# Two operands' transposes moved from TensorE to SyncE's DMAs, with five changes of order, in a transformer step on eight cores

## The chip, the cores and the metric

The kernel runs on the 8 cores of one Trainium2 chip, one and the same program on every core with its own eighth of the batch. A core has TensorE (PE in the profile), VectorE (DVE), ScalarE (ACT), GpSimd (POOL) and SyncE (SP), each with an instruction queue that it works off in order, and 16 DMA engines. The metric is the device time of the slowest core in microseconds (us); a version is timed in several runs and the median counts. Instructions of different engines are ordered by semaphores alone: an instruction waits at the head of its queue until a semaphore has reached a number, and everything behind it waits with it.

## The reference

One layer of a hybrid encoder, for 2048 prompt rows and 64 sample rows on each core (17 tiles: 16 of 128 rows and one of 64). In short:

```
h   = rmsnorm(x);  z = h @ w_in  -> q, k, v, u
a   = sliding-window attention(q, k, v)  with sinks and a shared relative bias
m   = trailing mean pools of u minus u, mapped per group
x1  = x  + rmsnorm(concat(a, m) @ w_out)
x2  = x1 + rmsnorm((silu(h2 @ w_gate) * (h2 @ w_up)) @ w_down),   h2 = rmsnorm(x1)
y   = x2 + sigmoid(x2 @ w_ple_gate) * (p @ w_ple)
```

D is 1024, the FFN is 2816 wide (22 chunks of 128), p has 256 columns. The last line is called the gate here: it needs x2 (128 x 1024) and p (128 x 256) of each tile with the columns on the partitions, which means transposed, as the stationary operand of its matmuls.

## The kernel before

The program has two parts. The first is a loop over 41 steps (`STEPS`), four steps for a slot of two row tiles. A step `n` does the scores of attention item `n` (64 query rows), the transposes and products of items 2 and 3 steps back (`LAG`), and pieces of the projections for the next slot, of the pool map for the slot before (`pool_map`, L464, at the first step of a slot), of w_out for tiles done (`w_out_rows`, L560, placed by `WO_AT`) and of norms. PSUM has 8 banks; the projections, pool maps and norm transposes take banks 3, 4 and 5 in turn (`ring`), w_out's rows 6 and 7 (`rows_ring`). Whoever takes a bank waits until its last user has been read out (`P.take`).

Before the loop stands a start: weights wA come in two halves by GpSimd's DMAs (L1450 and L1455), and the bias table is written to memory by ScalarE and read back in shifted rows, Hk and Hks (L977, L978), which PE multiplies into the bias (L695 to L701).

From the last steps of the loop on the second part runs, the FFN by six groups of tiles, (0,1,2), (3,4,5), (6,7,8), (9,10,11), (12,13), (14,15,16). For each group PE does 22 chunks, each the gate matmuls (L578) and the up matmuls (L585), into banks 0 and 1 or 2 and 3 in turn; ScalarE makes silu of the gate (L896), VectorE the product (L1215). Then come the down matmuls tile by tile (L601), with the norm transposes of the next group's tiles between them (`down_order`); VectorE adds the residual (`ffn_norm`, L1224 and L1228) and writes the next group's columns (`norm_cols`, L1088), in the same order.

The gate of a group's tiles runs between the chunks of the next group. The tables `PT_AT` and `PR_AT` say after which chunk the transposes and the rows of a tile are put. For tile t:
- ScalarE casts x2 to bf16 in `x2b` one chunk ahead (`ple_cast`, L943). It waits for VectorE's read of the tile before, since `sig_x2`, the tanh's output, lies on the bytes of `x2b` and `x2T`.
- PE transposes x2b in eight pieces (L622) and p in two (L613) into PSUM; ScalarE copies the first to `x2T` (L950), VectorE the second to `pT`, times 0.5 (L1254).
- PE multiplies pT with wpe (L663) and x2T with wpg (L670, 16 matmuls); ScalarE makes the tanh (L959), VectorE multiplies (L1261) and adds (L1264).
- SyncE stores y (`y_store`, L1550) and loads the x1 of tile t+3 into the buffer that is free when the store has landed (`xs_load`, L1545). GpSimd loads p two tiles ahead (`p_load`, L1445).

GpSimd also makes the rstd of all norms (L1376, L1379), the normalised probabilities and the window sums (L1407), in one queue.

The functions that the diff touches, with the line numbers of the profile:

Of the kernel before, what the change touches and what calls it, by code (L numbers as in the profile page):

```python
# [12 lines left out]
ALU = mybir.AluOpType  # L13
# [80 lines left out]
def build_program():  # L94
# [210 lines left out]
    def down_order(g):  # L305

        tiles, after = GROUPS[g], list(GROUPS[g + 1] if g < 5 else ())
        out = []
        for j, t in enumerate(tiles):
            now = after if j == len(tiles) - 1 else after[:1]  # L310
            out += [("norm", u) for u in now] + [("down", t)]
            after = after[len(now):]
        if g == 0:
            out = [("norm", 3), ("down", 0), ("down", 1), ("norm", 4), ("down", 2), ("norm", 5)]
        return out


    PT_AT = {g: {5 * j + 1 if g != 4 else 6 * j + 3: t for j, t in enumerate(GROUPS[g - 1])} for g in range(1, 6)}
    PR_AT = {g: {5 * j + 3 if g != 4 else 6 * j + 6: t for j, t in enumerate(GROUPS[g - 1])} for g in range(1, 6)}
# [9 lines left out]
    X1_SP = (0, 1, 2, 4, 5)  # L329
    HALF = 255  # L330

    P = PsumCounts()
    ring = itertools.cycle((3, 4, 5))
# [15 lines left out]
    with contextlib.ExitStack() as stack:  # L349
# [20 lines left out]
        ld_ck = sem("ld_ck"); ld_vsc = sem("ld_vsc"); ld_spx = sem("ld_spx"); st_kv = sem("st_kv")  # L370
# [26 lines left out]
        def tensor(pe):  # L397
# [208 lines left out]
            def p_rows_transposes(t):  # L606
                rows = rows_of(t)
                bank = 6 if t < 16 else 3
                for s, v in P.take(("p", t), bank, (d_pT, t + 1)):
                    pe.wait_ge(s, v)  # L610
# [5 lines left out]
            def ple_transposes(t):  # L616
                rows = rows_of(t)
                for s, v in P.take(("x2", t), 4, (a_x2T, t + 1)):
                    pe.wait_ge(s, v)
# [6 lines left out]
            def last_ple():  # L626

                rows = rows_of(16)
                for h in range(2):
                    for s, v in P.take(("x2h", h), 2 + h, (a_x2T, 17 + h)):  # L630
                        pe.wait_ge(s, v)
# [4 lines left out]
                for hf in range(2):  # L636
                    for s, v in P.take(("pe", 16, hf), hf, (d_y, 17 + hf)):
                        pe.wait_ge(s, v)
                    pe.wait_ge(d_pT, 17)
# [3 lines left out]
                for h in range(2):  # L643
                    pe.wait_ge(a_x2T, 17 + h)
# [9 lines left out]
            def ple_rows(t):  # L654
# [3 lines left out]
                for hf in range(2):  # L658
                    for s, v in P.take(("pe", t, hf), 6 + hf, (d_y, t + 1)):
                        pe.wait_ge(s, v)  # L660
                    pe.wait_ge(d_pT, t + 1)
# [3 lines left out]
                pe.wait_ge(a_x2T, t + 1)  # L665
# [21 lines left out]
            for z in z_of(0, 4, 1):  # L687
                proj(0, z)
# [13 lines left out]
            for z in z_of(0, 3):  # L702
                proj(0, z)
            for n in range(STEPS):
# [15 lines left out]
                for c in GU_AT.get(n, ((), ()))[0]:  # L720
                    gate_up(0, c)
                if 1 <= i < 9 and cc == 0:
                    pool_map(i - 1)
                if 0 <= n - LAG < NITEM:
                    p_transposes(n - LAG)
# [6 lines left out]
                if n in WO_AT and WO_AT[n] < 16:  # L732
                    w_out_rows(WO_AT[n])
# [13 lines left out]
            for g in range(6):  # L747
                for c in range(EARLY if g == 0 else 0, NFC):
                    gate_up(g, c)
                    if c in PT_AT[g]:  # L750
# [35 lines left out]
        def scalar(act):  # L786
# [192 lines left out]
            for z in z_of(0, 4, 1):  # L979
# [3 lines left out]
            for z in z_of(0, 3):  # L983
                qk_copy(0, z)
# [40 lines left out]
            for g in range(6):  # L1025
# [3 lines left out]
                for c in range(EARLY if g == 0 else 0, NFC):  # L1029
# [3 lines left out]
                    if c in PT_AT[g]:  # L1033
# [33 lines left out]
        def vector(dve):  # L1067
# [189 lines left out]
            def ple_add(t):  # L1257
# [6 lines left out]
                dve.tensor_tensor(out=xs2[t % 3][0:rows, :], in0=PQ[3][0:rows, :], in1=xs2[t % 3][0:rows, :], op=ALU.add).then_inc(d_y, 1)  # L1264
# [72 lines left out]
            for g in range(6):  # L1337
                for c in range(EARLY if g == 0 else 0, NFC):
                    times_up(g, c)
                    if c in PT_AT[g]:  # L1340
# [22 lines left out]
        def gpsimd(pool):  # L1363
# [77 lines left out]
            def p_load(t):  # L1441
                if t > 1:
# [11 lines left out]
            pool.wait_ge(ld_wA[0], 16)  # L1454
            pool.dma_start(out=wA[:, :, 640:1280], in_=w_in_v[:, :, 640:1280]).then_inc(ld_wA[1], 16)  # L1455
# [3 lines left out]
            for n in range(STEPS):  # L1459
# [17 lines left out]
                if n in HB2_AT:  # L1477
                    rstd("n2", HB2_AT[n])
# [39 lines left out]
        def sync(sp):  # L1518
# [27 lines left out]

            def y_store(t):
# [117 lines left out]
```

## Time and profile before

| | us |
|---|---|
| median of 3 runs | 853.12 (852.87 to 855.34) |
| the profiled execution | 852.36 |
| its span on the slowest core | 850.6 |
| spans of the 8 cores | 841.7 to 850.6 |
| PE busy | 793.0 (93% of the span) |
| DVE, ACT, POOL busy | 347.2, 305.3, 211.0 |

The profile is of one execution. Times are from the start of the span on the slowest core. Busy times of PE are those of its instructions on the clock; its matmuls overlap, so neighbours in a list can end after the next one has started, and the chain of waits, in which each piece ends where the next begins, is the better list for adding up.

### The profile page before, as it was taken

How to read it: one execution, taken by the hardware profiler on the slowest of the kernel's cores; microseconds unless marked ns; L12 is line 12 of the kernel's file. 1: busy time of each engine (PE TensorE's matmuls, PEld its weight loads, DVE VectorE, ACT ScalarE, POOL GpSimd, SP SyncE). 2: the span in 40 equal slices, each digit the busy share in tenths (PEclk: the TensorE clock that was granted, in tenths of full speed). 3: DMA queues.
4: the chain of work that ended last, by engine and by line, in shares of the span. 5: the costliest groups of instructions: out<-in, count | busy, mean ns of one | idle time of the engine just before them, and what ended most of it. 6: DMA issues, size and time to landing. Idle time of an engine off the chain costs nothing.

```text
span 850.6 us, 13533 instructions; the slowest of 8 cores (841.7 to 850.6 us)
## 1 busy us (share of the span) xinstructions
PE 793.0 (93%) x5296; PEld 479.8 (56%) x5296; DVE 347.2 (41%) x765; ACT 305.3 (36%) x750; POOL 211.0 (25%) x278
## 2 busy tenths in 40 slices
PE   3689999989889999799999999999999999999997
PEld 2467666655545555355554555555554678466643
DVE  3374777775564531413223422232222324242125
ACT  1375777776443231222321333123230224131123
POOL 2175676655441121300131002310030103100010
PEclk9798999999999999999999999999999999999999
DMA  8899799932139889531220122101120013111001
GB/s 158 167 210 188 148 210 211 228 127 83 75 81 185 194 158 217 97 62 53 78 100 1 42 67 75 50 1 57 53 89 12 4 53 102 39 33 61 1 2 62
DMA packets 38511, 81.55 MB, mean 96 GB/s; under 512 B 3816, under 2 KB 20074, under 8 KB 38449
## 3 DMA queue, kind: packets, MB, share of 16 engines
q0 software_dynamic: 22800, 32.02, 23.4%
q1 hardware_dynamic: 14641, 48.03, 16.5%
q10 hardware_dynamic: 1008, 0.65, 0.4%
q8 instruction: 42, 0.69, 0.3%
q14 instruction: 20, 0.16, 0.1%
HBM read 89.01 MB, written 17.66 MB: 125 GB/s over the span
## 4 chain that ended last, share of the span: by engine, by line
PE 55%; DVE 1%; issue 1%; POOL 0%; ACT 0%; ACTq 0%; DVEq 0%
PE PS L601 16%; PE PS L585 15%; PE PS L578 15%; PE PS L670 6%; PE PS L663 2%; PE PS L622 1%; PE PS L405 1%; PE PS L650 0%; DVE PS L1224 0%; PE PS L613 0%; DVE PS L1245 0%; DVE xn L1228 0%; POOL stats L1379 0%; DVE xn L1247 0%; ACT sig_hb L933 0%
## 5 line engine op out<-in xcount | busy, mean ns | idle before, releaser
L578 PE MATMUL PS<-hT,wg 128*128 128x384 bf16 (+2 forms) x1056 | 180.5, 314 | 5.9 <-DVE hT L1088 5.9
L585 PE MATMUL PS<-hT,wu 128*128 128x384 bf16 (+2 forms) x1056 | 179.6, 313 | 0.8 <-DVE actT L1215 0.8
L578 PEld LDWEIGHTS PS<-hT,wg 128*128 128x128 bf16 x1056 | 102.3, 98 | 61.5 <-DVE hT L1088 6.0
L585 PEld LDWEIGHTS PS<-hT,wu 128*128 128x128 bf16 x1056 | 103.5, 98 | 55.7 <-DVE actT L1215 1.0
L1215 DVE TENSOR_TENSOR actT<-PS,sg 128x384 bf16<-128x384 f32 (+2 forms) x116 | 60.1, 518 | 163.4 <-PE PS L585 148.7
L896 ACT ACTIVATE sg<-PS 128x384 f32<-128x384 f32 (+2 forms) x116 | 53.3, 459 | 143.8 <-PE PS L578 113.9
L422 PE MATMUL PS<-hT,wA 128*128 128x256 bf16 (+1 forms) x576 | 76.4, 289 | 5.9 <-DVE uTs L1128 2.9
L1376 POOL TENSOR_SCALAR stats<-stats 128x1 f32<-128x1 f32 (+1 forms) x50 | 12.2, 245 | 275.1 <-ACT hb L802 123.7
L1224 DVE SCALAR_TENSOR_TENSOR PS<-PS,stats,gb 128x1024 f32<-128x1024 f32 x16 | 20.7, 1291 | 128.0 <-POOL stats L1379 128.0
L1420 POOL TENSOR_TENSOR Pn<-Sb,stats 128x768 bf16<-128x768 f32 (+3 forms) x36 | 47.5, 1318 | 98.4 <-DVE stats L1178 90.9
L422 PEld LDWEIGHTS PS<-hT,wA 128*128 128x128 bf16 x576 | 57.8, 102 | 17.3 <-issue 3.6
L601 PE MATMUL PS<-wd_b,actT 128*128 128x512 bf16 (+1 forms) x272 | 64.3, 379 | 0.0
L601 PE MATMUL PS<-wd_c,actT 128*128 128x512 bf16 (+1 forms) x272 | 63.8, 379 | 0.0
L874 ACT ACTIVATE Sb<-Sb,stats 128x193 f32<-128x193 f32 (+3 forms) x132 | 57.5, 442 | 6.8 <-DVE stats L1164 5.2
L670 PE MATMUL PS<-wpg,x2T 128*128 128x512 bf16 x256 | 57.9, 379 | 0.0
L1445 POOL DMA_DIRECT2D pbf<-p_p x16 | 9.0, 566 | 189.3 <-PE PS L613 189.3
L906 ACT ACTIVATE x2b<-PS 128x1024 bf16<-128x1024 f32 x14 | 14.3, 1024 | 115.2 <-PE PS L601 93.5
L601 PE MATMUL PS<-wd_a,actT 128*128 128x512 bf16 (+1 forms) x204 | 49.6, 379 | 0.0
L1164 DVE CUSTOM_DVE_ANT_0 Sb<-PS,bias 128x193 f32<-128x193 f32 x120 | 35.4, 351 | 24.5 <-PE PS L480 24.4
L1261 DVE SCALAR_TENSOR_TENSOR PS<-sig_x,PS 128x1024 f32<-128x1024 f32 x14 | 17.2, 1229 | 67.8 <-ACT sig_x L959 67.8
L601 PEld LDWEIGHTS PS<-wd_b,actT 128*128 128x128 bf16 (+1 forms) x272 | 26.8, 99 | 31.9
L601 PEld LDWEIGHTS PS<-wd_c,actT 128*128 128x128 bf16 (+1 forms) x272 | 26.8, 99 | 31.9
(170 smaller groups left out, 1021.8 us busy)
## 6 DMA issues: line engine op xcount, KB each, us to landing
xn<-x_p SPq DMA_DIRECT2D x16, 512.0 KB, 7.7
xr<-x_p SPq DMA_DIRECT2D x16, 512.0 KB, 6.1
sc_x<-xr SPq DMA_DIRECT2D x16, 512.0 KB, 7.3
xn<-sc_x SPq DMA_DIRECT2D x16, 512.0 KB, 4.4
xn<-sc_x POOLq DMA_DIRECT2D x11, 512.0 KB, 3.7
y_p<-xn SPq DMA_DIRECT2D x11, 512.0 KB, 2.8
wg<-w_gate POOLq DMA_DIRECT2D x4, 1024.0 KB, 15.0
wu<-w_up POOLq DMA_DIRECT2D x4, 1024.0 KB, 21.1
```

The lines of the kernel that those rows point to most:

```text
L422: m = pe.matmul(PF[bank][:, j * n:(j + 1) * n], wA[:, k, wc:wc + 128], hT[s % 2][:, k, 0:n], start=(k == 0), stop=(k == 7))
L578: m = pe.matmul(PF[gbank][:, 0:n], wg[blk][:, k, cc:cc + 128], hT2[:, k, 0:n], start=(k == 0), stop=(k == 7))
L585: m = pe.matmul(PF[ubank][:, 0:n], wu[blk][:, k, cc:cc + 128], hT2[:, k, 0:n], start=(k == 0), stop=(k == 7))
L601: m = pe.matmul(PF[bank + hf][0:rows, :], actT[:, c, j * 128:j * 128 + rows], wd(c)[:, hf * 512:(hf + 1) * 512], start=(c == 0), stop=(c = ...
L670: m = pe.matmul(PF[4 + hf][0:rows, :], x2T[:, k, 0:rows], wpg[:, k, hf * 512:(hf + 1) * 512], start=(k == 0), stop=(k == 7))
L874: act.activation(out=Sb[a % 2][:, pi, 0:1 + nk], in_=Sb[a % 2][:, pi, 0:1 + nk], func=AF.Exp, bias=stats[:, c0 + pi:c0 + pi + 1], scale=1. ...
L896: act.activation(out=sg[:, 0:GN[g]], in_=PF[b][:, 0:GN[g]], func=AF.Silu).then_inc(a_sg, 1)
L1164: dve.tensor_tensor_reduce(out=sb_[:, pi, 0:1 + nk], in0=src, in1=add, scale=-1.0, scalar=3.0e38, op0=ALU.add, op1=ALU.min, accum_out=stat ...
L1215: dve.tensor_tensor(out=actT[:, c, 0:n], in0=PF[P.bank(uk)][:, 0:n], in1=sg[:, 0:n], op=ALU.mult).then_inc(d_act, 1)
L1224: dve.scalar_tensor_tensor(out=pq[0:rows, :], in0=pq[0:rows, :], scalar=stats[0:rows, c + 4:c + 5], in1=gb[0:rows, :], op0=ALU.mult, op1=A ...
L1261: dve.scalar_tensor_tensor(out=PQ[3][0:rows, :], in0=sig(t)[0:rows, :], scalar=1.0, in1=PQ[3][0:rows, :], op0=ALU.add, op1=ALU.mult).then_ ...
L1420: pool.tensor_tensor(out=Pn[a % 2][:, 0:np_, k0:k0 + nk], in0=Sb[a % 2][:, 0:np_, 1:1 + nk], in1=stats[:, c0 + 8:c0 + 8 + np_].unsqueeze(2 ...
```

## The change

The five orders:
- At the start PE does all projections of slot 0 that it has weights for before the bias, the second half of wA is not asked for until the bias rows have landed, and the first 25 users of the ring have five banks.
- At the first step of a slot the rows of w_out, where there are some, come first, then the attention's transposes, then the pool map.
- GpSimd's rstd of the second norm comes ahead of the window sums.
- In the first FFN group the norm transposes of tile 5 come ahead of the second half of tile 2's down matmuls, and the first half of those moves ahead of them as well.
- The gate's rows stand one chunk later in groups 2, 3 and 5 (`PR_AT`), and in group 4 the cast and transposes stand one chunk earlier (`PT_AT`).

For tiles 0 to 13 (`DMA_T` = 14) the transposes of x2 and p are DMAs of SyncE, from x2b to x2T and from the loaded p to pT, in place of PE's transposes and of the copies out of PSUM. The factor 0.5 on p moves to VectorE's last addition. Tiles 14 to 16 stay as they were.

```diff
-            out = [("norm", 3), ("down", 0), ("down", 1), ("norm", 4), ("down", 2), ("norm", 5)]
+            out = [("norm", 3), ("down", 0), ("down", 1), ("norm", 4), ("norm", 5), ("down", 2)]
...
-    PT_AT = {g: {5 * j + 1 if g != 4 else 6 * j + 3: t for j, t in enumerate(GROUPS[g - 1])} for g in range(1, 6)}
-    PR_AT = {g: {5 * j + 3 if g != 4 else 6 * j + 6: t for j, t in enumerate(GROUPS[g - 1])} for g in range(1, 6)}
+    PT_AT = {g: {5 * j + 1 if g != 4 else 6 * j + 2: t for j, t in enumerate(GROUPS[g - 1])} for g in range(1, 6)}
+    PR_AT = {g: {5 * j + 4 if g != 4 else 6 * j + 6: t for j, t in enumerate(GROUPS[g - 1])} for g in range(1, 6)}
...
+    DMA_T = 14
...
-    ring = itertools.cycle((3, 4, 5))
+    ring = itertools.chain((3, 4, 5, 6, 7) * 5, itertools.cycle((3, 4, 5)))
...
# PE, ple_rows
-                    pe.wait_ge(d_pT, t + 1)
+                    if t < DMA_T:
+                        pe.wait_ge(ld_pT[t % 2], 16 * (t // 2 + 1))
+                    else:
+                        pe.wait_ge(d_pT, t - DMA_T + 1)
...
-                pe.wait_ge(a_x2T, t + 1)
+                if t < DMA_T:
+                    pe.wait_ge(ld_x2T, 16 * (t + 1))
+                else:
+                    pe.wait_ge(a_x2T, t - DMA_T + 1)
...
# PE, start and loop
-            for z in z_of(0, 4, 1):
+            for z in z_of(0, 4, 1, 3):
                 proj(0, z)
...
-            for z in z_of(0, 3):
-                proj(0, z)
...
+                rows_first = cc == 0 and n in WO_AT and WO_AT[n] < 16
+                if rows_first:
+                    w_out_rows(WO_AT[n])
+                if 0 <= n - LAG < NITEM:
+                    p_transposes(n - LAG)
                 if 1 <= i < 9 and cc == 0:
                     pool_map(i - 1)
-                if 0 <= n - LAG < NITEM:
-                    p_transposes(n - LAG)
...
# PE, FFN
-                    if c in PT_AT[g]:
+                    if c in PT_AT[g] and PT_AT[g][c] >= DMA_T:
                         ple_transposes(PT_AT[g][c])
...
                     if what == "norm":
+                        if t == 5:
+                            down(2, 0)
                         norm_transposes("n2", t, 6 + GROUPS[g + 1].index(t) % 2)
...
                     elif t == 1:
                         for hf in range(2):
                             down(1, hf, 14)
-                        down(2, 0)
...
# ACT, ple_cast
-                    full_of(("x2", t - 1))
+                    if t - 1 < DMA_T:
+                        act.wait_ge(ld_x2T, 16 * t)
+                    else:
+                        full_of(("x2", t - 1))
...
# DVE, ple_add
-                dve.tensor_tensor(out=xs2[t % 3][0:rows, :], in0=PQ[3][0:rows, :], in1=xs2[t % 3][0:rows, :], op=ALU.add).then_inc(d_y, 1)
+                dve.scalar_tensor_tensor(out=xs2[t % 3][0:rows, :], in0=PQ[3][0:rows, :], scalar=0.5 if t < DMA_T else 1.0, in1=xs2[t % 3][0:rows, :],
+                                         op0=ALU.mult, op1=ALU.add).then_inc(d_y, 1)
...
# POOL
             def p_load(t):
-                if t > 1:
+                if t > 1 and t - 2 < DMA_T:
+                    pool.wait_ge(ld_pT[t % 2], 16 * (t // 2))
+                elif t > 1:
                     full_of(("p", t - 2))
...
             pool.wait_ge(ld_wA[0], 16)
+            pool.wait_ge(ld_hk, 48)
             pool.dma_start(out=wA[:, :, 640:1280], in_=w_in_v[:, :, 640:1280]).then_inc(ld_wA[1], 16)
...
+                if n in HB2_AT:
+                    rstd("n2", HB2_AT[n])
                 if n == 1:
...
-                if n in HB2_AT:
-                    rstd("n2", HB2_AT[n])
...
# SP
+            def ple_transposes(t):
+
+                sp.wait_ge(ld_p[t % 2], 16 * (t // 2 + 1))
+                if t > 1:
+                    sp.wait_ge(full[P.bank(("pe", t - 2, 1))], P.filled(("pe", t - 2, 1)))
+                sp.dma_start(out=pT[t % 2][:], in_=pbf[t % 2][:], transpose=True).then_inc(ld_pT[t % 2], 16)
+                sp.wait_ge(a_x2b, t + 1)
+                if t > 0:
+                    sp.wait_ge(full[P.bank(("pg", t - 1, 1))], P.filled(("pg", t - 1, 1)))
+                sp.dma_start(out=x2T[:], in_=x2b[:], transpose=True).then_inc(ld_x2T, 16)
...
             for g in range(1, 6):
                 for t in GROUPS[g - 1]:
+                    if t < DMA_T:
+                        ple_transposes(t)
                     y_store(t)
                     xs_load(t + 3)
```

## Rows read from the trace of the kernel before

**Rows 1.** The page, chain that ended last, its shares of the span by line:
```profile
PE PS L601 16%; PE PS L585 15%; PE PS L578 15%; PE PS L670 6%; PE PS L663 2%; PE PS L622 1%; PE PS L405 1%; PE PS L650 0%; DVE PS L1224 0%; PE PS L613 0%; DVE PS L1245 0%; DVE xn L1228 0%; POOL stats L1379 0%; DVE xn L1247 0%; ACT sig_hb L933 0%
```

**Rows 2.** Stretches: length, busy us (instructions) by engine, granted clock, DMA share, GB/s.
```profile
100.00:200.00 100.00, 90.91 (x802) 62.56 (x800) 72.28 (x228) 74.03 (x237) 63.27 (x72) 0.98 0.77 178
...
362.00:745.00 383.00, 382.21 (x2358) 222.32 (x2359) 114.28 (x156) 101.47 (x169) 51.26 (x77) 1.00 0.17 52
```

**Rows 3.** Chain in order of time around tile 4: start, length, line:
```profile
488.63 0.45 PE PS L622 x8
489.07 0.11 PE PS L613 x2
...
494.38 0.86 PE PS L663 x4
495.25 3.45 PE PS L670 x16
498.70 1.30 PE PS L578 x8
```

**Rows 4.** The same chain in groups 4 and 5:
```profile
683.00 3.45 PE PS L670 x16
...
701.80 0.87 PE PS L578 x8
...
756.92 1.09 PE PS L578 x8
```

**Rows 5.** Timelines after rows matmuls: start, length, engine, line, operation, [idle before <-releaser]:
```profile
498.80 1.02 ACT L959 ACTIVATE sig_x<-PS 128x1024 f32<-128x1024 f32 x1 [5.18 <-PE PS L670]
...
501.25 1.06 ACT L943 ACTIVATE x2b<-xr 128x1024 bf16<-128x1024 f32 x1 [0.72 <-DVE PS L1261]
...
502.37 0.34 SPq L1550 DMA_DIRECT2D y_p<-xn  x1
...
505.90 0.32 SPq L1545 DMA_DIRECT2D xn<-sc_x  x1
...
690.52 0.38 ACT L896 ACTIVATE sg<-PS 128x256 f32<-128x256 f32 x1 [0.46 <-DVE actT L1215]
...
692.84 0.32 SPq L1545 DMA_DIRECT2D xn<-sc_x  x1
```

**Rows 6.** DMA issues from 470 to 745: count, size, median us to landing:
```profile
xn<-sc_x SPq DMA_DIRECT2D x6, 512.0 KB, 3.6
```

**Rows 7.** Queues: packets, MB, share; 17 to 19 us, 488 to 490.1 us, whole span:
```profile
q10 hardware_dynamic: 490, 0.36, 70.6%
...
q1 hardware_dynamic: 144, 0.52, 74.5%
...
q0 software_dynamic: 22800, 32.02, 23.4%
```

**Rows 8.** Timeline of the start, PE and GpSimd:
```profile
18.06 0.96 POOL L1455 DMA_DIRECT2D wA<-w_in  x1 [6.77 <-DMA wA<-w_in]
...
27.94 2.90 PE L695 MATMUL PS<-Hk,j 128*128 128x384 f32 x4 [5.01 <-issue]
...
37.02 1.91 PE L435 MATMUL PS<-wA,hT 128*128 128x128 bf16 x16
```

**Rows 9.** Timeline, PE's pool maps of slot 0 and of a later slot:
```profile
58.66 1.11 PE L464 MATMUL PS<-dT,wpl 128*128 128x256 bf16 x4 [2.45 <-DVE uT L1125]
...
136.84 0.90 PE L464 MATMUL PS<-dT,wpl 128*128 128x256 bf16 x4 [1.20 <-DVE uT L1125]
```

**Rows 10.** Timeline near 238 us, ScalarE and PE:
```profile
236.71 1.15 ACT L811 ACTIVATE hb<-xn,stats 128x1024 bf16<-128x1024 f32 x1 [4.52 <-POOL stats L1379]
...
238.18 0.40 PE L498 MATMUL PS<-ident,Pn 128*128 128x128 bf16 x4 [3.53 <-ACT aT L880]
```

**Rows 11.** Timeline at the start of FFN group 1, VectorE and PE:
```profile
357.18 1.21 DVE L1088 TENSOR_TENSOR hT<-PS,gcol 128x1024 bf16<-128x1024 bf16 x1
...
362.03 2.74 PE L578 MATMUL PS<-hT,wg 128*128 128x384 bf16 x8 [5.87 <-DVE hT L1088]
```

More of the change, by code:

```diff
@@ L369, in build_program @@
         ld_p = [sem("ld_p%d" % i) for i in range(2)]
-        ld_ck = sem("ld_ck"); ld_vsc = sem("ld_vsc"); ld_spx = sem("ld_spx"); st_kv = sem("st_kv")
+        ld_x2T = sem("ld_x2T"); ld_pT = [sem("ld_pT%d" % i) for i in range(2)]; ld_ck = sem("ld_ck"); ld_vsc = sem("ld_vsc"); ld_spx = sem("ld_spx"); st_kv = sem("st_kv")
         d_ident = sem("d_ident"); d_gcol = sem("d_gcol"); d_wpl = sem("d_wpl"); d_clear = sem("d_clear"); d_rsb = sem("d_rsb"); d_bias = sem("d_bias")
@@ L608, in p_rows_transposes @@
                 bank = 6 if t < 16 else 3
-                for s, v in P.take(("p", t), bank, (d_pT, t + 1)):
+                for s, v in P.take(("p", t), bank, (d_pT, t - DMA_T + 1)):
                     pe.wait_ge(s, v)
@@ L617, in ple_transposes @@
                 rows = rows_of(t)
-                for s, v in P.take(("x2", t), 4, (a_x2T, t + 1)):
+                for s, v in P.take(("x2", t), 4, (a_x2T, t - DMA_T + 1)):
                     pe.wait_ge(s, v)
@@ L629, in last_ple @@
                 for h in range(2):
-                    for s, v in P.take(("x2h", h), 2 + h, (a_x2T, 17 + h)):
+                    for s, v in P.take(("x2h", h), 2 + h, (a_x2T, 17 + h - DMA_T)):
                         pe.wait_ge(s, v)
@@ L638, in last_ple @@
                         pe.wait_ge(s, v)
-                    pe.wait_ge(d_pT, 17)
+                    pe.wait_ge(d_pT, 17 - DMA_T)
                     for k in range(2):
@@ L643, in last_ple @@
                 for h in range(2):
-                    pe.wait_ge(a_x2T, 17 + h)
+                    pe.wait_ge(a_x2T, 17 + h - DMA_T)
                     for hf in range(2):
@@ L731, in tensor @@
                     sample_caches()
-                if n in WO_AT and WO_AT[n] < 16:
+                if n in WO_AT and WO_AT[n] < 16 and not rows_first:
                     w_out_rows(WO_AT[n])
@@ L978, in scalar @@
             act.dma_start(out=Hks[:], in_=bass.AP(tensor=rb_dram.tensor, offset=48, ap=[[256, 8], [1, 16], [1, 144]])).then_inc(ld_hk, 16)
-            for z in z_of(0, 4, 1):
+            for z in z_of(0, 4, 1, 3):
                 qk_copy(0, z)
@@ L982, in scalar @@
                 row_squares("n1", t)
-            for z in z_of(0, 3):
-                qk_copy(0, z)
             for n in range(STEPS):
@@ L1032, in scalar @@
                     silu(g, c)
-                    if c in PT_AT[g]:
+                    if c in PT_AT[g] and PT_AT[g][c] >= DMA_T:
                         ple_copy(PT_AT[g][c])
@@ L1339, in vector @@
                     times_up(g, c)
-                    if c in PT_AT[g]:
+                    if c in PT_AT[g] and PT_AT[g][c] >= DMA_T:
                         ple_copy(PT_AT[g][c])
```

## The prediction

> **What bounds the kernel now.** I read the chain that ended last by line, then the busy time by stretch, then the chain in order of time through one tile, and last PE's gaps. The chain is matmul lines, L601, L585, L578 and L670, and the two lines that this change takes off PE hold places in it: L622 with 1% of the span and L613 with less than half a percent [rows 1]. From 362 to 745 us PE is busy for 382.21 of 383.00 us at a granted clock of 1.00; from 100 to 200 us it is busy 90.91 of 100 [rows 2]. So in the FFN stretch every microsecond that PE doesn't work is a microsecond of the kernel and every wait put in front of PE is one too; in the attention stretch PE has gaps, and what is gained there is a gap that goes.
>
> **The transposes taken off PE.** In the chain by time one tile's transposes are 0.45 us (eight of x2) and 0.11 us (two of p) between two gate/up chunks [rows 3]. Fourteen tiles at 0.56 us are 7.8 us, all in the saturated stretch: **-7.8 us**. ACT loses its copy into x2T and DVE its copy into pT; both engines wait for PE there, so that is worth nothing. The last add of DVE takes a factor 0.5 and stays one instruction in the same place: nothing.
>
> **What the DMAs put in its place.** SyncE's queue is in order. For tile t it now holds: transpose of p(t), transpose of x2(t), the store of y(t), the load of x for tile t+3. So the transposes of a tile stand behind the store of tile t-1 and behind the load of tile t+2, which waits until that store has landed. Call T the end of PE's rows matmuls (L670) of tile t-1. For tile 4 T is 498.70 [rows 3]: tanh at T+0.1, the cast of the next x2 at T+2.55 to T+3.6, the store at T+3.7, the load only at T+7.2 [rows 5]. For tile 9 T is 683.00 + 3.45 = 686.45 [rows 4] and the load goes out at T+6.4 [rows 5]. Such a load lands 3.6 us later [rows 6], at T+10.0 to T+10.8, and the transposes' data come behind it in the same queue. The cast, done at T+3.6, isn't what they wait for.
>
> When does PE need them? It runs five chunks of two times 1.30 us, then the p matmuls (0.86 us), then x2's [rows 3]: T+13.9 in groups 1 to 3. In group 4 it is six chunks of 2 x 0.87 us, T+11.3; in group 5 five of 2 x 1.09 us, T+11.8 [rows 4]. That holds for the nine tiles that follow another tile in their group (six in groups 1 to 3, two in group 4, one in group 5). The first tile of a group has no store and no load just ahead of it and the whole of the first chunks for its transpose; I take nothing there.
>
> How long 256 KB and 64 KB take to transpose no row of before shows. If one source row of 256 B goes as a packet, x2 and p have 1024 + 256 = 1280, 80 for each of 16 engines. The nearest row is ScalarE's queue with small packets: 490 packets (735 B) took 70.6% of 16 engines over 2 us, 46 ns each, so 80 x 46 ns = **3.7 us**; I take this. The low end is the plain copy: 144 packets, 0.52 MB, 74.5% of 2.1 us is 1.56 us of every engine for 512 KB, 1.0 us for 320 KB. The high end is the mean packet of GpSimd's queue over the run: 23.4% of 16 x 850.6 us over 22800, 140 ns, 11.2 us [rows 7].
> - At 3.7 us x2T is there at T+13.7 to T+14.5: 0 to 0.6 us late in groups 1 to 3, 0.3 x 6 = 1.9 us; at T+13.7 in group 4, 2.4 x 2 = 4.8 us; at T+14.5 in group 5, 2.7 us. Sum **+9.4 us**.
> - At 1.0 us nothing is late but the cast: in group 4 it now stands directly behind the tanh, ahead of the silu (0.38 us) of the first chunk after T, which so ends at T+4.0 [rows 5]; PE wants that chunk's bank back after four matmul groups of 0.87 us, at T+3.5. So 0.55 x 2 = +1.1 us (at 3.7 us it hides in the wait for x2T).
> - At 11.2 us: 7.7 x 6 + 9.9 x 2 + 10.2 = +76 us.
> Each further microsecond of transposing costs 9 us, one for each of the nine tiles. Behind SyncE's longer waits stand only the store and the load of x that group g+1 wants; both have a group's time. GpSimd's load of the next p now waits for the DMA instead of PE's transposes, and behind it stand the norm rows of the next group: a few us later, nothing but perhaps in group 4, where I count it in the stall.
>
> The Trainium skill speaks on both sides here. "DMA: Bandwidth & Descriptors", section Latency and other measured facts, has a transposing DMA at 261 GB/s and about 350 to 400 when contiguous: 320 KB in 0.9 to 1.25 us (an estimate from that page), which is the low end. "VectorE: DVE Perf Modes", section The three transpose paths, gives 1309 ns for one 128x128 block through a DMA; ten blocks one after the other would be 13.1 us, beyond the high end. No run so far shows which holds.
>
> **The orders.**
> - Start. GpSimd's second load of wA went out at 18.06 and now waits for the bias rows (Hk), which PE had at 27.94 after 5.01 us of idling; PE took the V matmuls, which need that wA, at 37.02 [rows 8]. With the load out of their way the rows may land between 20 and 25, and wA then comes 2 to 7 us later, less up to 3 us because two x tiles no longer share its engines. PE's V matmuls go later by -1 to +5 us, middle +2.5. Five banks in place of three for the first 25 uses free the pool map of slot 0 from the bank of a projection, where PE idled 2.45 us [rows 9], about -1.5. Net **+1 us** (-4 to +5).
> - w_out's rows ahead of the pool map, at the first step of a slot: PE idled 1.20 us before the pool map in four slots (88, 112, 137 and 161 us; one row stands) [rows 9], waiting until DVE had copied the projection out of the bank. Now 3.4 us of matmuls stand there first. But ScalarE's exps stand behind its copy of the pool map and come some 3 us later; the loop transposes two steps later and should take that. **-4 us** (-4.8 to +2).
> - The n2 rstd ahead of the window sums: PE idled 3.53 us at 238 us because ScalarE's norm rows, and the copy of the attention output behind them, waited 4.52 us for GpSimd [rows 10]. **-3 us** (-3.5 to 0).
> - Norm 5 ahead of tile 2's down matmuls: PE idled 5.87 us before group 1 (ready from 356.2) for DVE's norm columns of tile 5, which stood behind tile 2's residual. They now follow those of tile 4, which DVE ran at 357.18 to 358.4 [rows 11]: done at 359.6, not 362.0. **-2.4 us** (-5.9 to 0).
> Sum of the orders: **-8.4 us** (-18 to +7).
>
> **Sum.** The profiled execution took 852.4 us with a span of 850.6. -7.8 + 9.4 - 8.4 = -6.8 gives 845.6; the median of the runs stands 0.7 above the profiled one, so **846 us**.
>
> **Rivals.**
> 1. The transposes are slow (the other side). The queue behind the load of x can't deliver before PE comes, and PE waits at L670 on nine tiles. It decides from where the stalls eat 6.8 us more, 3.7 + 6.8/9 = 4.45 us for the pair, 56 ns a packet. At the high end the time is 846 - 9.4 + 76 = 913 us; at 6 us, 846 + 2.3 x 9 = 867. For it: two-byte transposes write other pieces than a copy does, and GpSimd's packets of 0.5 to 4 KB averaged 140 ns, though many of them under contention; against it: the FFN stretch has the DMA engines 17% busy [rows 2], so nothing contends. 0.25. (By the skill's 1309 ns a block the time would be 846 + 9.4 x 9 = 931.)
> 2. The transposes run like copies, 1.0 us, and are hidden: 846 - 9.4 + 1.1 = 838 us. For it: the copies of 512 KB beside them do; against: small packets paid 46 ns each. 0.25. (The skill's 261 GB/s gives the same.)
> 3. The orders give back what they take: the late wA delays the start by 5, the step of the exps eats the 1.2 us of each slot, and only the two late gaps close: +3.5 + 0 - 3 - 2.4 = -2 in place of -8.4; 846 + 6.4 = 852 us, no change that can be told. 0.17.
> Forecast 846 (842 to 850): 0.33.
>
> **Numbers.** 0.3% (2.6 us) is about what a measurement of this kernel can tell from no change. Faster: forecast 0.33, rival 2 0.24: 0.57. Same: rival 3 with a little of the others: 0.15. Slower: rival 1 and a bad start: 0.28. The forecast's own range is 842 to 850; the range for 8 in 10 takes in rival 2 and rival 1 up to 6 us of transposing: 838 to 868.
>
> **What would show it.** Right: L622 and L613 left with a few instructions of the last tiles; PE's waits at L670 (and its weight loads) of 0 to 3 us on tiles that follow another tile, released by a DMA, longest in groups 4 and 5; SyncE's transposes issued at about T+7; the gap at group 1's start near 3.4 us; the 1.20 us gaps gone; the 3.53 gone. Wrong: waits at L670 on every tile, first ones too (the transposes alone are long); a wait of PE at 35 to 45 us for wA over 5 us; new waits of PE for ScalarE's exps in the slots. If the idle before L670 sums to over 17 us, the kernel is slower and rival 1 was right.

## The result and the profile after

The changed kernel takes **845.69 us** (median of 4 runs, 844.77 to 846.50) against 853.00 for the kernel before in the same session (4 runs, 852.10 to 855.34): 0.990 of its time, 95% interval 0.988 to 0.993. The forecast was 846. The total came out; two of the terms of its sum did not, and that their errors cancel is luck. The profiled execution took 845.17 us with a span of 843.4 on core 2. (Runs that a lower clock on one die made over 1% longer are left out of the medians and ratios here and below; in the session of the last two experiments that leaves two of eleven of the kernel before, so the intervals there are wide, and e8 is read on cores 4 to 7 for the same reason.)

The page of the kernel after, its SyncE queue (packets, MB, share of 16 engines) and the chain that ended last by line, which answer to [rows 7] and [rows 1]:

```profile
q1 hardware_dynamic: 33457, 52.62, 20.5%
...
PE PS L603 16%; PE PS L580 16%; PE PS L587 16%; PE PS L678 6%; PE PS L562 5%; DMA wd_c<-w_down 3%; PE PS L424 3%; POOL Pn L1433 2%; DMA wA<-w_in 2%; PE PS L668 1%; POOL stats L1392 1%; PE PS L407 1%; DMA xn<-sc_x 1%; DMA pT<-pbf 1%; DMA rb_
```

L603, L580, L587 and L678 are the lines that were L601, L578, L585 and L670. The transposes of the gate (L622 and L613 of [rows 1]) are gone from the chain, and a DMA into pT stands in it with 1%.

One core's span hides where time went, since which core is the slowest, and how late its start is, differ from run to run. The table is therefore a mean over the eight cores of one execution each, worked out in every core's trace from the first matmul of the stage named to that of the next (items are the attention's; groups are those of the FFN):

| us, mean of 8 cores | before | after | one order undone (e3) | transposes first in the queue (e6) | best (b2) |
|---|---|---|---|---|---|
| start to item 8 | 80.9 | 83.2 | 82.9 | 83.4 | 81.5 |
| items 8 to 16 | 48.7 | 48.7 | 48.7 | 48.7 | 47.1 |
| items 16 to 28 | 86.1 | 87.9 | 85.6 | 87.4 | 85.4 |
| item 28 to the first gate chunk | 23.0 | 19.4 | 18.8 | 19.4 | 18.8 |
| to group 1 | 118.0 | 115.8 | 116.3 | 117.2 | 115.4 |
| groups 1 to 3 | 306.5 | 301.0 | 301.0 | 300.9 | 300.5 |
| group 4 | 74.3 | 75.8 | 76.6 | 73.9 | 72.6 |
| group 5 and the end | 108.0 | 107.1 | 107.4 | 106.3 | 106.3 |
| sum | 845.5 | 838.9 | 837.3 | 837.0 | 827.6 |

From item 8 on a stage repeats within about 1 us in kernels that agree there, groups 2 and 3 within 0.1. The start does not, and the stretch to group 1 does less well (115.4 to 117.2 with the new order): on some cores PE waits there for the last part of w_down, up to 3.7 us in e6.

**The nine later tiles.** The chain in order of time around tile 5 of the kernel after (start, length, line), which answers to [rows 3]:

```profile
492.11 3.45 PE PS L678 x16
...
505.96 1.30 PE PS L580 x8
507.26 1.30 PE PS L587 x8
508.56 0.05 issue
508.62 0.81 PE PS L668 x3
509.43 3.45 PE PS L678 x16
```

The first line is tile 4's rows, which end at T = 495.56. Between two chunks stand 0.05 us and tile 5's rows: no transposes, and no wait. SyncE's queue before it (timeline: start, length, engine, line, operation):

```profile
499.23 0.34 SPq L1577 DMA_DIRECT2D y_p<-xn  x1
501.86 0.33 SPq L1561 DMA_DIRECT2D xn<-sc_x  x1
502.28 1.18 SPq L1568 DMA_TRANSPOSE pT<-pbf  x1
503.55 1.67 SPq L1572 DMA_TRANSPOSE x2T<-x2b  x1
```

The store went out at T+3.7, the load of x at T+6.3, x2's transpose at T+8.0; PE wanted x2T at T+13.9. That is the queue as predicted. The DMA issues from 470 to 745 us (count, KB each, median us from issue to landing), and a stretch, 463 to 468 us, with little else on the queue than one x2T:

```profile
xn<-sc_x SPq DMA_DIRECT2D x6, 512.0 KB, 3.5
...
pT<-pbf SPq DMA_TRANSPOSE x9, 3.9
x2T<-x2b SPq DMA_TRANSPOSE x9, 3.6
...
q1 hardware_dynamic: 1056, 0.26, 23.7%
x2T<-x2b SPq DMA_TRANSPOSE x1, 3.3
```

23.7% of 16 engines over 5 us is 19.0 us for 1056 packets: **18 ns a packet**, where the prediction took 46. (The KB of the transposing DMAs stand in no row; by the program they are 64 and 256.) With 3.6 us x2T landed at T+11.6, 2.3 us ahead of PE, against a predicted T+13.7 to T+14.5.

**Groups 4 and 5.** PE's waits from 640 to 780 us (engine, line, releaser: us in total, times, longest):

```profile
PE PS L580 <- ACT sg L906: 2.2, 3, 1.3
PE PS L668 <- DMA pT<-pbf: 1.6, 2, 0.8
PE PS L587 <- DVE actT L1226: 0.8, 1, 0.8
...
```

The third was there before. The first two are new, 3.8 us on this core and 2.1 to 4.1 on the eight, 3.0 in the mean: here PE comes back earlier, and p's transpose is late by 0.8. Of the 2.2 us two waits of 0.45 us are the silu behind the cast. The longest comes by a detour (timelines of GpSimd, ScalarE, PE):

```profile
705.18 0.53 POOL L1460 DMA_DIRECT2D pbf<-p_p  x1 [15.87 <-DMA pT<-pbf]
...
712.79 1.06 ACT L812 ACTIVATE hb<-xn 128x1024 bf16<-128x1024 f32 x1 [2.16 <-DMA xn<-sc_x]
...
714.27 0.83 PE L580 MATMUL PS<-hT,wg 128*128 128x256 bf16 x6 [1.27 <-ACT sg L906]
```

GpSimd stood 15.87 us for pT of tile 11 before it could load the next p; the load of x1 for the next norm, behind it in GpSimd's queue, went out late; ScalarE's squares waited for that load, and the silu stood behind them.

**Norm 5.** VectorE and PE at the start of group 1, which answers to [rows 11]:

```profile
357.06 2.34 DVE L1099 TENSOR_TENSOR hT<-PS,gcol 128x1024 bf16<-128x1024 bf16 x2
...
359.46 1.78 PE L580 MATMUL PS<-hT,wg 128*128 128x384 bf16 x5 [3.40 <-DVE hT L1099]
```

The columns of tiles 4 and 5 now stand one behind the other, and PE's gap is 3.40 us for 5.87.

### The profile page after: what moved, and what is told of

It is laid out like the page before. It is cut to its first block, busy times and chain, and to the rows that moved or that the text cites. A ratio compares the mean times of both kernels' runs of the same rounds, so it can differ in the third digit from the quotient of the medians.

```text
span 843.4 us, 13178 instructions; the slowest of 8 cores (836.1 to 843.4 us)
## 1 busy us (share of the span) xinstructions
PE 780.3 (93%) x5108; PEld 471.0 (56%) x5156; DVE 346.3 (41%) x751; ACT 288.7 (34%) x736; POOL 210.1 (25%) x278
## 3 DMA queue, kind: packets, MB, share of 16 engines
q0 software_dynamic: 22800, 32.02, 23.8%
## 4 chain that ended last, share of the span: by engine, by line
PE 70%; DMA 10%; POOL 6%; issue 5%; DVE 4%; ACT 4%; SPq 0%; ACTq 0%; POOLq 0%; DVEq 0%
PE PS L603 16%; PE PS L580 16%; PE PS L587 16%; PE PS L678 6%; PE PS L562 5%; DMA wd_c<-w_down 3%; PE PS L424 3%; POOL Pn L1433 2%; DMA wA<-w_in 2%; PE PS L668 1%; POOL stats L1392 1%; PE PS L407 1%; DMA xn<-sc_x 1%; DMA pT<-pbf 1%; DMA rb_scratch<-rsb 1%
## 5 line engine op out<-in xcount | busy, mean ns | idle before, releaser
L580 PE MATMUL PS<-hT,wg 128*128 128x384 bf16 (+2 forms) x1056 | 180.5, 314 | 5.6 <-DVE hT L1099 3.4
L587 PE MATMUL PS<-hT,wu 128*128 128x384 bf16 (+2 forms) x1056 | 179.2, 313 | 0.8 <-DVE actT L1226 0.8
L580 PEld LDWEIGHTS PS<-hT,wg 128*128 128x128 bf16 x1056 | 102.6, 98 | 63.7 <-DVE hT L1099 3.9
L587 PEld LDWEIGHTS PS<-hT,wu 128*128 128x128 bf16 x1056 | 103.3, 98 | 55.5 <-DVE actT L1226 1.0
L1389 POOL TENSOR_SCALAR stats<-stats 128x1 f32<-128x1 f32 (+1 forms) x50 | 11.6, 232 | 247.1 <-ACT hb L812 104.6
L603 PE MATMUL PS<-wd_c,actT 128*128 128x512 bf16 (+1 forms) x272 | 63.8, 379 | 0.4 <-DMA wd_c<-w_down 0.4
L603 PE MATMUL PS<-wd_b,actT 128*128 128x512 bf16 (+1 forms) x269 | 63.8, 379 | 0.2
L678 PE MATMUL PS<-wpg,x2T 128*128 128x512 bf16 x256 | 57.9, 379 | 0.0
L603 PE MATMUL PS<-wd_a,actT 128*128 128x512 bf16 (+1 forms) x191 | 47.0, 379 | 0.8 <-issue 0.2
L812 ACT ACTIVATE hb<-xn 128x1024 bf16<-128x1024 f32 (+1 forms) x34 | 35.7, 1052 | 28.9 <-DMA xn<-sc_x 24.0
L603 PEld LDWEIGHTS PS<-wd_c,actT 128*128 128x128 bf16 (+1 forms) x272 | 26.7, 98 | 32.6 <-issue 0.9
L603 PEld LDWEIGHTS PS<-wd_b,actT 128*128 128x128 bf16 (+1 forms) x272 | 26.8, 99 | 31.9
```

Of the source, the lines that this page charges most:

```text
L580: m = pe.matmul(PF[gbank][:, 0:n], wg[blk][:, k, cc:cc + 128], hT2[:, k, 0:n], start=(k == 0), stop=(k == 7))
L587: m = pe.matmul(PF[ubank][:, 0:n], wu[blk][:, k, cc:cc + 128], hT2[:, k, 0:n], start=(k == 0), stop=(k == 7))
L603: m = pe.matmul(PF[bank + hf][0:rows, :], actT[:, c, j * 128:j * 128 + rows], wd(c)[:, hf * 512:(hf + 1) * 512], start=(c == 0), stop=(c = ...
L678: m = pe.matmul(PF[4 + hf][0:rows, :], x2T[:, k, 0:rows], wpg[:, k, hf * 512:(hf + 1) * 512], start=(k == 0), stop=(k == 7))
L812: act.activation(out=hb[n % 2][0:rows, :], in_=src[0:rows, :], func=AF.Square, scale=1.0 / 32.0, accum_out=stats[0:rows, c:c + 1]).then_in ...
```

## The experiments

Each is the kernel after with the edit shown, if nothing else is said. Expectations are quoted as written before each run. The first four were timed in one session (before: 852.21); of the others, but for the last two, one trace each is read.

**e1_dma_alone: the transposes by DMA without the five orders.** All orders put back as in the kernel before.

> The kernel before with SyncE's transposes alone (and the gate's places in the chunks that go with them), without the other orders. Theory A, read from the changed kernel's trace: the transposes are hidden in groups 1 to 3 and 5, which get shorter by about 1.7 us each, and group 4 loses about 1.2; about -5 us against before, 848 us. Theory B, the prediction's terms: -7.8 + 9.4 = +1.6, no gain, 853 to 855 us, with PE waits of 0 to 3 us at L678 or L668 on nine tiles.

850.07 us, ratio 0.997 (0.995 to 0.998).

**e2_orders_alone: the orders without the DMAs.**

```
-    DMA_T = 14
+    DMA_T = 0
```

> The changed kernel with every tile transposed by PE as before (DMA_T = 0), all orders kept. Theory A: the orders are worth only what the two late gaps gave (about -3.5 at 238 us and -2.5 at group 1) less a later start of 1 to 2 us and 1 us before item 28: -2 to -4, 849 to 851 us. Theory B: -8.4, 844 to 845 us, faster than the changed kernel or equal to it.

850.65 us, ratio 0.997 (0.996 to 0.999). The mean core, 846.7 before, was 843.4 in e1 and 843.6 in e2, 3.3 and 3.1 less; 6.4 together, against 6.9 of the kernel after (839.8). The parts add up in the mean core. The slowest core stood 4.1 above the mean before, 5.0 in e1 and 4.8 in e2, so their times show less; why is open (in e1's profile the two slowest cores also waited 3.3 and 2.0 us for the last part of w_down ahead of group 1, the others 0.1 at most).

The times were below what the prediction's terms gave for the DMAs alone (853 to 855) and above it for the orders alone (844 to 845): both terms were off, in opposite directions.

**e3_rows_last: w_out's rows behind the pool map again.**

```
-                rows_first = cc == 0 and n in WO_AT and WO_AT[n] < 16
-                if rows_first:
-                    w_out_rows(WO_AT[n])
+                if 1 <= i < 9 and cc == 0:
+                    pool_map(i - 1)
                 if 0 <= n - LAG < NITEM:
                     p_transposes(n - LAG)
-                if 1 <= i < 9 and cc == 0:
-                    pool_map(i - 1)
...
-                if n in WO_AT and WO_AT[n] < 16 and not rows_first:
+                if n in WO_AT and WO_AT[n] < 16:
```

> The changed kernel with w_out's rows behind the pool map and the transposes again, as before. Theory A: a slot of the loop is as long either way (24.35 us from item 8 to 16 in both traces, halved), the gap only sits elsewhere; 845 to 846 us as the changed kernel, and the 1.20 us gaps before the pool map are back in place of gaps of 0.59, 0.36 and 0.83. Theory B: +4 us, 849 to 850 us.

**841.58 us**, ratio 0.988 (0.986 to 0.990), better than either theory had it: this order doesn't gain 4 us, it costs some 3. Both stretches of the stage table in which it acts show it: from item 16 to the first gate chunk 107.2 with it, 104.4 without, and items 8 to 16 unmoved. PE's waits from item 16 to the first gate chunk, in the kernel before (core 0), after (131.7 to 239.4 us, core 0) and in e3 (128 to 234 us, core 1):

```profile
PE PS L498 <- ACT aT L880: 6.2, 5, 3.5
...
PE PS L464 <- DVE uT L1125: 2.4, 2, 1.2
```

```profile
PE PS L500 <- ACT aT L890: 7.4, 8, 1.6
...
PE PS L424 <- DVE hT L1099: 1.3, 3, 0.6
```

```profile
...
PE PS L500 <- ACT aT L887: 2.5, 5, 0.6
PE PS L466 <- DVE uT L1133: 2.4, 2, 1.2
```

Left out are two waits of 3.1 and 2.9 us that are the same in all three. Against e3, rows first took the 2.4 us before the pool map away and put 5 us at the attention's transposes in its place. How, in the kernel after near 190 us (ScalarE's and PE's timeline, core 0):

```profile
187.01 0.38 ACT L890 ACTIVATE aT<-PS 128x256 bf16<-128x256 f32 x1 [1.13 <-PE PS L524]
192.96 1.08 ACT L876 ACTIVATE plT<-PS 128x512 bf16<-128x512 f32 x2 [5.57 <-PE PS L466]
...
197.86 0.38 ACT L890 ACTIVATE aT<-PS 128x256 bf16<-128x256 f32 x1
...
198.30 0.40 PE L500 MATMUL PS<-ident,Pn 128*128 128x128 bf16 x4 [1.61 <-ACT aT L890]
```

ScalarE stood 5.57 us for the pool map, now behind the rows; its exps, squares and the next copy of the attention output (aT) come behind that in its queue, and PE's transposes wait for that copy.

**e4_wA_at_once: the second half of wA asked for at once.** Without `pool.wait_ge(ld_hk, 48)`.

> The changed kernel without GpSimd's wait for the bias rows ahead of the second half of wA. Theory A: the wait makes the V matmuls start later (34.8 us on the mean of the cores in place of 33.4 without the one late core); without it they start 1 to 2 us earlier and the time is 844 us. Rival: the wait is what keeps the bias rows from arriving late on the unlucky core (27.9 us in the profile of before) and so shortens the slowest core; without it the slowest core is 1 to 3 us later, 847 to 849 us.

844.98 us, ratio 0.991 (0.988 to 0.993): the wait neither gains nor loses anything that can be told in the time. By its trace the wait is no help, and perhaps a cost: the second half of wA landed at 33.2 us in the mean of the cores, against 34.7 in the kernel after, the bias rows came as early (PE's bias matmuls from 24.6 to 25.2 us, against 23.8 to 26.0), and the start to item 8 took 80.9 us. It is one execution, and the start does not repeat, so this stays open.

**e5_loads_early: with e3's edit, GpSimd's weight loads one step earlier.** It asks why items 8 to 16 take 48.7 us with or without the gap at the pool map.

```
-                if n in (4, 8, 12, 16):
-                    load_gate_up(n // 4 - 1)
+                if n in (3, 7, 11, 15):
+                    load_gate_up(n // 4)
```

> The kernel after with w_out's rows back behind the pool map (as in e3_rows_last) and GpSimd's loads of the gate and up weights issued one step earlier (steps 3, 7, 11, 15 in place of 4, 8, 12, 16), where GpSimd idled 4.74 us. Theory A (a slot of the attention stretch lasts as long as one loop of waits: DVE's sum of a softmax, GpSimd's normalising of it, its window sums, its two load issues of 0.92 and 0.88 us, the next normalising, two rstds, ScalarE's norm rows, its copy of the attention output, PE's transposes, DVE; PE's own gap of 1.20 us is not in it): items 8 to 16 take 48.7 - 2 x 1.8 = 45.1 us at best, where PE's own work of 45.1 ends the gain; between 45.1 and 47, PE's idle there below 2 us in place of 3.6. Rival (PE's waits for DVE's copies set the slot's length, GpSimd is only beside it): 48.7 as before.

Items 8 to 16 took 48.0 us: neither 48.7 nor 45.1 to 47. The theory was half right. A slot of the kernel before has two branches of waits beside each other, each released by VectorE (timelines of GpSimd and PE, core 0):

```profile
113.09 1.47 POOL L1420 TENSOR_TENSOR Pn<-Sb,stats 128x768 bf16<-128x768 f32 x1 [4.63 <-DVE stats L1178]
...
118.06 0.97 POOL L1384 DMA_DIRECT2D wg<-w_gate  x1
119.03 0.88 POOL L1385 DMA_DIRECT2D wu<-w_up  x1
...
112.48 0.90 PE L464 MATMUL PS<-dT,wpl 128*128 128x256 bf16 x4 [1.20 <-DVE uT L1125]
125.10 0.40 PE L498 MATMUL PS<-ident,Pn 128*128 128x128 bf16 x4 [0.47 <-ACT aT L880]
```

PE's branch meets the pool map 1.20 us late; GpSimd's (normalising, window sums, two load issues of 1.85 us, rstds), through ScalarE, meets PE again at the transposes 12 us on, 0.47 late even after PE has stood those 1.20. So GpSimd's branch was the longer by that 0.47, and opening PE's alone gives nothing: the gap moves. PE's waits in items 8 to 16 (core 0) before and after, 3.3 and 3.6 us:

```profile
PE PS L464 <- DVE uT L1125: 2.4, 2, 1.2
PE PS L498 <- ACT aT L880: 0.9, 2, 0.5
```

```profile
PE PS L500 <- ACT aT L890: 2.4, 4, 0.8
PE PS L424 <- DVE hT L1099: 1.2, 2, 0.6
```

Opening GpSimd's alone gives the 0.35 us a slot that were measured, and leaves, in e5 (PE's timeline, core 2):

```profile
106.00 0.90 PE L466 MATMUL PS<-dT,wpl 128*128 128x256 bf16 x4 [1.20 <-DVE uT L1133]
130.01 0.90 PE L466 MATMUL PS<-dT,wpl 128*128 128x256 bf16 x4 [1.20 <-DVE uT L1133]
```

**e10_loads_rows: the loads early, rows first kept.** Both branches opened.

> The kernel after (w_out's rows first) with GpSimd's loads of the gate and up weights one step earlier. In e5_loads_early, rows last, items 8 to 16 took 48.0 us with one PE gap left in each slot, 1.20 us before the pool map. Theory A (w_out's rows first gained nothing in the kernel after because GpSimd's loop with the two load issues was as long as the slot; with that loop 1.8 us shorter the gap before the pool map is what remains): items 8 to 16 take 45.6 to 46.8 us, against 48.7 with rows first and loads late. Rival (another loop, through ScalarE's copies, is just as long): 47.5 to 48.7. In both the stretch from item 16 to the end of the slots stays some 2 us longer than with rows last.

47.1 us for the two slots, between the two ranges. Rows first now gains 0.45 us a slot here; from item 16 to the first gate chunk it still costs 2.9 us (107.1 for e5's 104.2), as expected. What is left in a slot (PE's timeline, core 1) is a third branch, through VectorE's columns of the next norm, and what remains of the second:

```profile
111.74 1.91 PE L424 MATMUL PS<-hT,wA 128*128 128x256 bf16 x16 [0.59 <-DVE hT L1099]
114.01 0.40 PE L500 MATMUL PS<-ident,Pn 128*128 128x128 bf16 x4 [0.36 <-ACT aT L890]
```

**e6_sp_order: another order in SyncE's queue.** p's transpose a tile ahead, x2's ahead of the load.

```
-                    if t < DMA_T:
-                        ple_transposes(t)
...
+                    if t == GROUPS[g - 1][0]:
+                        x2_transpose(t)
+                    if t + 1 < DMA_T:
+                        p_transpose(t + 1)
                     y_store(t)
+                    if t + 1 in GROUPS[g - 1]:
+                        x2_transpose(t + 1)
                     xs_load(t + 3)
```

> The kernel after with SyncE's queue in another order: p's transpose of a tile one tile earlier, x2's transpose ahead of the load of x three tiles on. Theory A (in group 4 the transposes come late only because they stand behind that load, which waits for the store; the transposing itself is some 1.3 us): no wait of PE for pT or x2T on any tile, and the 0.9 to 1.3 us wait for the silu late in group 4 goes too, since GpSimd's load of the next p no longer waits for a late pT; the two waits of 0.44 us for the silu behind the cast stay. Group 4 takes 73.6 to 74.2 us in place of 75.8, the last stretch 106.8 in place of 107.1; groups 1 to 3 unchanged. Rival (the transposes are late because of their own length or of what they wait for): group 4 stays above 75.

As theory A had it: group 4 73.9 us, the last stretch 106.3. PE's waits from group 1 on (core 5):

```profile
PE PS L580 <- DVE hT L1099: 3.4, 1, 3.4
PE PS L580 <- ACT sg L906: 0.9, 2, 0.4
PE PS L587 <- DVE actT L1226: 0.8, 1, 0.8
PE PS L668 <- DVE pT L1265: 0.3, 1, 0.3
```

No DMA is in the list, and the long wait for the silu went with the late pT that had caused it.

**e7_cast_late: the cast of group 4 where it stood.** `6 * j + 3` for `6 * j + 2` in `PT_AT`.

> The kernel after with ScalarE's cast of x2 in group 4 one chunk later, where it stood before the change. Theory A: the two waits of 0.44 us for a silu that stood behind the cast go, and x2T is no later, since the queue issues it at T+8 anyway: group 4 takes 74.9 us in place of 75.8. Rival (x2T is late because the cast is): group 4 grows by about 1.7 us for each of two tiles, to 78 or more.

Group 4 took 75.0 us for 75.8, as theory A had it; the two waits of 0.44 are gone, and PE meets pT earlier and waits up to 0.8 there.

**e8_x2_twice: x2 transposed twice.** PE and ScalarE wait for the second.

```
...
 sp.dma_start(out=x2T[:], in_=x2b[:], transpose=True).then_inc(ld_x2T, 16)
+sp.wait_ge(ld_x2T, 16 * (2 * t + 1))
+sp.dma_start(out=x2T[:], in_=x2b[:], transpose=True).then_inc(ld_x2T, 16)
```

> The kernel after with x2's transpose of each of the fourteen tiles made twice, one after the other (the second is issued when the first has landed, some 3.4 us more). It prices each further microsecond of transposing. In the trace of the kernel after x2T landed 2.0 to 2.4 us before PE wanted it on the six later tiles of groups 1 to 3, 0 to 0.5 us before on tiles 10, 11 and 13, and 5.8 to 9.4 us before on the first tiles of the groups. Theory A (this slack and nothing else): groups 1, 2 and 3 each longer by 2 x 1.2 = 2.4 us, group 4 by 2 x 3.2 = 6.4, the last stretch by 3.4: 17 us in all, PE waiting at the gate's rows for x2T. Rival 1 (the prediction's terms, no slack on nine tiles): 9 x 3.4 = 31 us, groups 1 to 3 each 6.8 us longer. Rival 2 (hidden everywhere): within 1 us of the kernel after.

PE's waits from group 1 on (core 0):

```profile
PE PS L678 <- DMA x2T<-x2b: 15.0, 9, 3.1
PE PS L668 <- DMA pT<-pbf: 1.4, 2, 0.9
...
```

The nine waits are the nine tiles of the prediction, and no other. They sum to 15 us, 0.6 to 1.6 each on the six tiles of groups 1 to 3 and 2.6 to 3.1 on tiles 10, 11 and 13, where the expected 3.4 us more on nine tiles without slack would be 31. So rival 1's mechanism is real, and on six of the nine tiles began only 2 us beyond what the transposes took.

The time grew by more than the waits. On cores 4 to 7 groups 1 to 3 took 308.1 us for 301.0, group 4 83.6 for 75.8 and the last stretch 112.4 for 107.1, 20 us in all, where theory A had 17. The difference lies at the ends of the three long waits, where PE's granted clock fell to half for 3.41 us (stretches as in [rows 2], with PE's weight loads in the second column; core 0, where the wait on tile 10 ended at 690.96 us and that on tile 11 at 712.31):

```profile
691.66:695.07 3.41, 3.41 (x10) 1.21 (x9) 0.00 (x0) 0.00 (x0) 0.00 (x0) 0.50 0.00 0
712.14:715.55 3.41, 3.24 (x8) 1.20 (x9) 0.00 (x0) 0.00 (x0) 0.60 (x1) 0.50 0.52 153
```

Half of 3.41 us three times is 5 us, by an estimate from these rows, and 15 and 5 are the 20.

**e9_plain: plain copies of the same bytes.** The fourteen tiles' gate then reads x2 and p that are not transposed.

```
...
-                sp.dma_start(out=x2T[:], in_=x2b[:], transpose=True).then_inc(ld_x2T, 16)
+                sp.dma_start(out=x2T[:], in_=x2b[:].rearrange("p (k c) -> p k c", k=8)).then_inc(ld_x2T, 16)
```

> The kernel after with plain copies of the same bytes in place of the fourteen tiles' transposes (so the gate's matmuls of these tiles read x2 and p that are not transposed). It prices the transposing against a copy. Theory A (a transposing DMA of 256 KB costs about what a copy costs, the lateness in groups 4 and 5 is that of the queue): landing 3.0 to 3.6 us, group 4 and the last stretch within 0.5 us of the kernel after (75.8 and 107.1). Rival (the transposing itself is what is late): landing 2 to 2.5 us, group 4 at 74 or below.

Group 4 75.6 us and the last stretch 106.4, for 75.8 and 107.1. Issues and landings from 470 to 745 us (core 5):

```profile
x2T<-x2b SPq DMA_DIRECT2D x9, 256.0 KB, 3.4
pT<-pbf SPq DMA_DIRECT2D x9, 64.0 KB, 3.3
```

They land 0.2 and 0.6 us sooner than the transposing ones. Theory A holds but for the last stretch, where the copies were 0.7 us better: the transposing as such costs under 1 us there, the queue the rest.

**b1_last_loads_sp and b2_rows16: what the runs point to.** b1 has the edits of e3, e5, e6 and e7; b2 also has w_out's rows first in the slots of steps 8, 12 and 16 alone.

> All that the runs so far point to: the kernel after with w_out's rows behind the pool map, the gate and up loads a step earlier, SyncE's queue in the order of e6_sp_order and the cast of e7_cast_late. By the stages of those runs: e5_loads_early's mean core 835.9 us, less 3.6 in group 4 (76.6 to 73.0) and 0.7 in the last stretch, 831.6; the slowest core and the launch stand some 6.4 above the mean core in e3_rows_last: 838 us. If the gains don't add up (a later wait in the place of one that goes) 840 to 842.

> As b1_last_loads_sp, with w_out's rows ahead of the pool map in the slots of steps 8, 12 and 16 alone, behind it in the later ones. Theory A (with the loads early the gap of 1.20 us before the pool map is open to it in these slots): 2 to 3.5 us less than b1_last_loads_sp, 835 to 836. Rival (as in the kernel after, rows first gives nothing): within 0.7 us of b1_last_loads_sp.

b2: **836.24 us** (834.25 to 845.58), ratio 0.983 (0.973 to 0.993); b1: 838.03 (834.37 to 845.94), ratio 0.985 (0.969 to 1.001). Both medians lie below the kernel after's 845.69, b1's at the 838 expected, but their intervals are wide and overlap the kernel after's, and b1's reaches past 1. The better evidence is the mean core of the profiled executions: 831.4 us in b1 and 827.6 in b2, against 838.9. By the traces b2's items 8 to 16 take 47.1 us and b1's 48.0, but the times don't tell b1 from b2, so theory A of b2 is shown in the stage and not in the time.

## Why the prediction was right, and where it was not

| step | predicted | measured | from |
|---|---|---|---|
| transposes off PE, 14 x 0.56 | -7.8 | -7.8 | groups 2 and 3: 101.65 to 99.98 and 101.21 to 99.53, 0.56 a tile |
| stalls behind the DMAs | +9.4 | about +3 | new waits of PE from group 1 on: 2.1 to 4.1 us on the eight cores |
| start | +1 | not to be told | start to item 8: 80.9 before, 81.1 to 83.4 in seven kernels with the new start and w_out's rows first |
| w_out's rows first | -4 | about +3 | e3: 841.58, stages 2.8 less |
| n2 rstd first | -3 | -4.2 | item 28 to the first gate chunk, 23.0 to 18.8 in e3 (19.4 with w_out's rows first) |
| norm 5 first | -2.4 | -2.5 | PE's gap 5.87 to 3.40 |

The forecast was right in its total because the second term was some 6 us too bad and the fourth some 7 us too good. Nothing in the prediction ties one to the other, so the total is luck. (With some +1.6 for the start, the seven kernels' mean less before's one execution, the measured terms sum to -7; the mean core moved by -6.9.)

**The stalls: the term that was mis-sized.** The order in the queue, T+6.4 to T+7.2 for the load, the nine tiles, PE's arrival: all as predicted. The price of the pair was not. 46 ns a packet came from ScalarE's queue at the start, where 490 packets of 735 B moved; packets of 256 B within SBUF took 18. On tile 5 x2T was there at T+11.6, which is 9.8 for the load (6.3 and 3.5) and 1.8 for the pair, for a predicted 3.7: 2.3 us of slack in groups 1 to 3 in place of 0 to 0.6 of delay. In groups 4 and 5 tile 10 was just in time and tiles 11 and 13 were late by 0 to 1.5 and 0.2 to 0.8 us over the cores, at p's matmuls, in place of 2.4 and 2.7 at x2's. The low end named the wait for the silu behind the cast, 0.55 x 2; 0.45 x 2 came. What stood in no case is the 0.9 to 1.3 us by way of GpSimd: the text said that its load of p would wait, and put "nothing but perhaps in group 4", where it counted it in the stall.

Rival 2 (the transposes run like copies) was nearly right in mechanism, as e9 shows: 3.6 against 3.4 us to land. Its 838 us failed on the orders. The trace sides with the Trainium skill's "DMA: Bandwidth & Descriptors", section Latency and other measured facts (a transposing DMA at 261 GB/s): 0.26 MB in 23.7% of 5 us is some 220 GB/s. It is far from the Trainium skill's "VectorE: DVE Perf Modes", section The three transpose paths, if its 1309 ns for one 128x128 block is added up over blocks: eight would be 10.5 us, by an estimate from that page, and x2's eight landed in 3.3.

**w_out's rows: the step that failed.** It took four gaps of 1.20 us [rows 9] for 4 us of time. A gap of PE is worth its length only if nothing else is as late; here GpSimd's branch was 0.47 us longer than PE's (e5), so nothing was to be had. And "the loop transposes two steps later and should take that" was wrong in the later slots: ScalarE's copy of the attention output stands behind the pool map's copy and the exps, and PE waited 5 us more for it (e3). New waits of PE for ScalarE's exps were among the signs of being wrong that the prediction named.

**Rival 3** had the gain of the slots at 0, which is what items 8 to 16 show, and yet the time went down as the DMAs cost less.

**The smaller orders.** The two gaps at one place each, with a wait of one engine behind another's queue read off the trace, closed as read. The stage with the gap at 238 us gave 4.2, beyond the range of -3.5 to 0: the wait there fell from 3.53 to 0.5 us in e3, 3.1 less, and in the kernel before the granted clock was 0.50 from 239.21 to 242.62 us, behind the wait, while it was 1.00 through this stretch in e3. The prediction had no term for that. The start was read off the slowest core alone: its bias matmuls began at 27.94 us [rows 8], those of the other seven at 23.1 to 24.7, so on them there was little to bring forward. The 1.5 us for five banks did not come: where PE idled 2.45 us for the bank [rows 9], it idles 3.64 us for aT in the kernel after (at 59 us, core 2), and in e3 1.54 us for another of VectorE's copies and 1.50 for aT: other waits in the same place.

## What to carry to other kernels

- Before a gap is priced, follow both waits at its end: the engine that is next late, and by how much. In a loop through four engines, opening one branch gives the difference to the next longest, here 0, 0.35 or 0.8 us a slot for one, the other and both.
- A DMA put in an ordered queue costs what stands ahead of it. Put the transfer that the bound engine waits for ahead of the one that has a group's time; here that turned 1.5 us lost in group 4 into 0.4 gained.
- When one engine's transfer gives a buffer back later, look at everything behind the waiting load in the other queue.

## What the runs showed of the hardware

- A transposing DMA on SyncE holds its queue for 1.2 us (1.18 and 1.67 in the rows shown, 2.08 once on that core), where a plain store or load of 512 KB held it 0.33 and a plain copy of the same bytes within SBUF about 0.5 (e9).
- 256 KB of two-byte elements transposed within SBUF landed 3.3 us after issue with the queue empty, at 18 ns for a packet of 256 B on each of 16 engines.
- After PE had stood 2.6, 3.1 and 3.1 us (e8) and 3.53 us (the kernel before, at 238 us), its granted clock was 0.50 (1.2 GHz) for 3.41 us each time; after the waits of up to 1.3 us in group 4 of the kernel after (core 2) it stayed at 1.00. So a long wait of PE cost more than its length here.
